# One weight slot traded for four expert-row slots, with trunk tiles sharing space

### What does this kernel compute?

```python
def layer(h, mem):
    a = rmsnorm(h, g_mix)
    proj = a @ w_in                       # latents q 384, kv 256, rope 32; retention q, k, v, gate 4 x 512
    o_mla = causal_attention(rmsnorm(c_q) @ w_uq, rmsnorm(c_kv) @ w_ukv, k_pe)
    o_ret = silu(r_g) * groupnorm(chunkwise_retention(r_q, r_k, r_v))
    h = h + concat(o_mla, o_ret) @ w_o
    a = rmsnorm(h, g_xattn)
    h = h + cross_attention(a @ w_xq, rmsnorm(mem, g_mem) @ w_xkv) @ w_xo
    t = rmsnorm(h, g_ffn)                 # expert mixer: 8 heads, 128 x 128 product keys
    q = t @ w_pq
    top_s, top_i = top_k(q . sub_keys, 16)            # both halves of each head
    best_s, best_c = top_k(top_s[0] + top_s[1], 16)   # 16 of 256 pairs
    expert = i1 * 128 + i2
    act = gelu(u_experts[expert] . t)
    h = h + sum_k softmax(best_s)_k * act_k * v_experts[expert]_k
    return rmsnorm(h, g_final)
```

### What was edited?

The weight ring has three slots in place of four, and `rows` has 17 in place of 13. The space for that comes from the weight slot and from `scratch`, which is half as large: the latents (`mp`) now lie in columns of `mix`, their transposes and the retention tiles in `probs` and `probs_t`. `kv_space` joins the row ring at fetch 296 (280 before) and `xkv_space` at fetch 500 (471 before). Both first memory products of the first group stand before its first block; before, one stood before each block, and the order of the chunks follows. The other edits allow groups of one block; the groups stay `((0, 1), (2, 3))`, for which they give the same plan.

```diff
-W_SLOTS = 4
-ROWS = 13
+W_SLOTS = 3
+MEM_FIRST = 1 if len(GROUPS[0]) == 1 else 2
+ROWS = 17
 X_UNTIL = 300
-KV_FROM = 280
-XKV_FROM = 471
+KV_FROM = 296
+XKV_FROM = 500
...
-SCRATCH = 3840
+SCRATCH = 1920
...
-        out += memory[:1] + [(g, "uq", 0), (g, "uq", 1), (g, "ukv", 0)] + memory[1:]
+        out += memory[:MEM_FIRST] + [(g, "uq", 0), (g, "uq", 1), (g, "ukv", 0)] + memory[MEM_FIRST:]
...
-        mp = cut(GMAX, QR + KVR + ROPE)
-        lora_t = cut(5, P)
+        mp = mix[:, :, D - (QR + KVR + ROPE):]
+        lora_t = probs[:, 1:3, :].rearrange("p a b -> p (a b)")[:, 0:5 * P].rearrange("p (c n) -> p c n", c=5)
...
         ret_in = cut(3, 4 * RD)
-        ret_qk = cut(3, 2 * RD)
-        ret_qk_t = cut(2, 2 * RD)
-        ret_s = cut(2, RD)
-        ret_kz = cut(2, RD)
         ret_gate = cut(3, RD)
+        flat = probs[:, :, :].rearrange("p a b -> p (a b)")
+        ret_qk = flat[:, 0:6 * RD].rearrange("p (a b) -> p a b", a=3)
+        ret_s = flat[:, 6 * RD:8 * RD].rearrange("p (a b) -> p a b", a=2)
+        ret_kz = flat[:, 8 * RD:10 * RD].rearrange("p (a b) -> p a b", a=2)
+        ret_qk_t = probs_t[:, :, 256:512]
...
-        rest = cut(2, KEYS)
-        square = cut(D)
+        rest = probs_t[:, 0, 0:2 * KEYS].rearrange("p (a b) -> p a b", a=2)
+        square = flat[:, 0:D]
...
-                    if g == 0:
-                        memory_product(j)
+                    if g == 0 and j == 0:
+                        for n in range(MEM_FIRST):
+                            memory_product(n)
...
-                        if g == 0 and b == blocks[-1] and h < 2 * XH - 2:
-                            memory_product(h + 2)
+                        if g == 0 and b == blocks[-1] and h < 2 * XH - MEM_FIRST:
+                            memory_product(h + MEM_FIRST)
```

More of the change, by code:

```diff
@@ L187 @@
 LATE = (0, 1, 2, 3, 5, 7, 9, 11)
-assert all(len(g) == 2 for g in GROUPS)
+assert all(len(g) <= 2 for g in GROUPS[:-1])
 def row_spaces():
@@ L247, in places_of, with share @@
     kinds = (["mp"] * 3 + (["pre"] * 2 + ["mla"] * H) * nb + ["ret"] * (RH * nb) + ["gap"] * 3 + ["add"] * 4
-             + ["gap"] + ["x"] * (XH * nb) + ["gap"] + ["add"] * 4 + ["gap"] * 2 + ["choose"] * (4 * PH))
-    return kinds + ["late"] * PH if g == len(GROUPS) - 1 else kinds
+             + ["gap"] + ["x"] * (XH * nb) + ["gap"] + ["add"] * 4 + ["gap"] * 2 + ["choose"] * ((nb + 2) * PH))
+    return kinds + ["late"] * (PH * (nb - 1)) if g == len(GROUPS) - 1 else kinds
 def step_plan():
-    places = [[(g, i, SHARES[kind]) for i, kind in enumerate(places_of(g))] for g in range(len(GROUPS))]
+    def share(g, kind):
+        return SHARES[kind] * (len(GROUPS[g]) / 2 if kind in ("mp", "add") else 1)
+    places = [[(g, i, share(g, kind)) for i, kind in enumerate(places_of(g))] for g in range(len(GROUPS))]
     starts = [places_of(g).index("choose") + 3 for g in range(len(GROUPS))]
@@ L282, in late_plan, with key_slot @@
     last = len(GROUPS) - 1
-    out = {(g + 1, i): (h, GROUPS[g][1]) for g in range(last) for h, i in enumerate(LATE)}
+    out = {(g + 1, i): (h, GROUPS[g][1]) for g in range(last) if len(GROUPS[g]) == 2 for h, i in enumerate(LATE)}
     first = places_of(last).index("late")
-    out.update({(last, first + h): (h, GROUPS[last][1]) for h in range(PH)})
+    out.update({(last, first + j * PH + h): (h, b) for j, b in enumerate(GROUPS[last][1:]) for h in range(PH)})
     return out
+def key_slot(h, b):
+    blocks = next(g for g in GROUPS if b in g)
+    j = b - blocks[0]
+    return 1 + h + PH * (j - 1) if j else 0
 class Signal:
@@ L377, in cut @@
                                 **dict(zip(names, shape)))
-        mp = cut(GMAX, QR + KVR + ROPE)
-        lora_t = cut(5, P)
+        mp = mix[:, :, D - (QR + KVR + ROPE):]
+        lora_t = probs[:, 1:3, :].rearrange("p a b -> p (a b)")[:, 0:5 * P].rearrange("p (c n) -> p c n", c=5)
         k_cat = cut(H, QK)
         q_cat = cut(H, QK)
-        q_t = scratch[:, GMAX * (QR + KVR + ROPE):][:, 0:H * P].rearrange("p (h n) -> p h n", h=H)
+        q_t = scratch[:, 0:H * P].rearrange("p (h n) -> p h n", h=H)
         rot_a, rot_b = probs_t[:, 0, 0:256], probs_t[:, 1, 0:256]
@@ L391, in build_trunk @@
         ret_in = cut(3, 4 * RD)
-        ret_qk = cut(3, 2 * RD)
-        ret_qk_t = cut(2, 2 * RD)
-        ret_s = cut(2, RD)
-        ret_kz = cut(2, RD)
         ret_gate = cut(3, RD)
+        flat = probs[:, :, :].rearrange("p a b -> p (a b)")
[3 more added lines that the diff above has]
+        ret_qk_t = probs_t[:, :, 256:512]
         at[0] = 0
         xq_t = cut(2, 2, GMAX * P)
-        rest = cut(2, KEYS)
-        square = cut(D)
-        key_s = sb("key_s", [P, 1 + PH, 2, TOPK])
-        key_i = sb("key_i", [P, 1 + PH, 2, TOPK], U32)
+        rest = probs_t[:, 0, 0:2 * KEYS].rearrange("p (a b) -> p a b", a=2)
+        square = flat[:, 0:D]
+        key_s = sb("key_s", [P, 1 + PH * (GMAX - 1), 2, TOPK])
+        key_i = sb("key_i", [P, 1 + PH * (GMAX - 1), 2, TOPK], U32)
         hit = sb("hit", [P, 2, TOPK, TOPK])
@@ L820, in _ @@
                                 hook(g)
-            for _ in range(PH):
+            for _ in range(PH * (len(GROUPS[-1]) - 1)):
                 hook(len(GROUPS) - 1)
@@ L1012, in _ @@
                          lora_std)
-                    if g == 0:
-                        empty_memory(j)
+                    if g == 0 and j == 0:
+                        for n in range(MEM_FIRST):
+                            empty_memory(n)
                     for i, n in ((0, 3), (1, 2)):
@@ L1055, in _ @@
                             empty(tl, probs_t[:, i % 2, 0:(b + 1) * P], tl.ap[:, 0:(b + 1) * P])
-                        if g == 0 and b == blocks[-1] and h < 2 * XH - 2:
-                            empty_memory(h + 2)
+                        if g == 0 and b == blocks[-1] and h < 2 * XH - MEM_FIRST:
+                            empty_memory(h + MEM_FIRST)
                         if h < H:
@@ L1150, in _ @@
                         gates(h - 1, blocks[0])
-                        for _ in range(3):
+                        for _ in range(nb + 1):
                             hook(g)
-            for _ in range(PH):
+            for _ in range(PH * (len(GROUPS[-1]) - 1)):
                 hook(len(GROUPS) - 1)
@@ L1275, in hook @@
                     h, b = late[(g, place[0])]
-                    choose_pairs(h, b, 1 + h)
+                    choose_pairs(h, b, key_slot(h, b))
                 place[0] = place[0] + 1 if (g, place[0] + 1) in plan else 0
@@ L1518, in _ @@
                     hook(g)
-                    choose_keys(h, blocks[1], 1 + h)
-                    hook(g)
-            for _ in range(PH):
+                    for b in blocks[1:]:
+                        choose_keys(h, b, key_slot(h, b))
+                        hook(g)
+            for _ in range(PH * (len(GROUPS[-1]) - 1)):
                 hook(len(GROUPS) - 1)
@@ L1525, in heads @@
                 for n in range(first, last):
+                    if n % PH == 0:
+                        expert_tokens(n // PH)
                     for step in range(HEAD_STEPS):
                         expert_step(n, n // PH, step)
-            expert_tokens(NBLK - 1)
             heads(loop_from, FINAL_FROM)
```

### Where does the old version spend its time?

One profiled execution on the slowest core, in us unless ns is written; L12 is line 12 of the kernel. 1 busy time (PEld: TensorE's weight loads), 2 busy tenths in 40 slices (PEclk: granted clock), 3 DMA queues, 4 the chain that ended last, 5 costly groups with the idle time before them and its releaser, 6 DMA issues.

```text
span 1876.3 us, 16659 instructions
## 1 busy us (share of the span) xinstructions
PE 1296.2 (69%) x4534; PEld 834.8 (44%) x4534; DVE 1307.4 (70%) x2774; ACT 400.5 (21%) x1029; POOL 1008.4 (54%) x1030
## 2 busy tenths in 40 slices
PE   7799899846568768789688896477556554344433
PEld 6588778724235334466456564243332222111111
DVE  1202312488888886777876877789779999977776
ACT  4422211211112324322212312112112210000201
POOL 0000000076663666766676773677667777777773
PEclk9899899978788879899899998787787777777777
DMA  6232232399987989999999999999989999999997
GB/s 222 86 139 112 90 112 90 138 400 388 341 305 267 344 330 400 419 385 421 420 406 420 420 421 376 378 376 420 355 334 379 405 398 387 419 420 420 419 420 300
DMA packets 166284, 623.10 MB, mean 332 GB/s; under 512 B 23216, under 2 KB 23472, under 8 KB 157232
## 3 DMA queue, kind: packets, MB, share of 16 engines
q0 software_dynamic: 147744, 537.99, 72.4%
q1 hardware_dynamic: 18448, 84.06, 11.8%
HBM read 619.88 MB, written 2.10 MB: 331 GB/s over the span
## 4 chain that ended last, share of the span: by engine, by line
PE 40%; DVE 39%; DMA 8%; issue 6%; ACT 4%; POOL 4%; POOLq 0%; DVEq 0%; ACTq 0%; SPq 0%
DVE rows L1246 13%; PE psum L517 13%; PE psum L581 6%; PE psum L595 6%; DVE kv_space L1246 4%; PE psum L717 4%; DVE h_sb L1261 4%; DMA rows<-in_u_experts,expert 3%; POOL rows L1577 2%; DMA rows<-in_v_experts,expert 2%; PE psum L546 2%; PE psum L611 2%; PE psum L620 2%; DVE xkv_space L1246 1%; DVE psum L1261 1%
## 5 line engine op out<-in xcount | busy, mean ns | idle before, releaser
L1577 POOL DMA_INDIRECT rows<-in_u_experts,expert x346 | 347.0, 1003 | 574.4 <-DVE expert L1351 402.3
L517 PE MATMUL psum<-rows,diag 128*128 128x512 f32 x812 | 405.9, 649 | 272.6 <-ACT diag L933 264.2
L1246 DVE CUSTOM_DVE_ANT_0 rows<-rows,psum 128x1024 f32<-128x1024 f32 x346 | 406.0, 1217 | 15.1 <-DMA rows<-in_u_experts,expert 11.6
L1577 POOL DMA_INDIRECT rows<-in_v_experts,expert x339 | 328.0, 967 | 147.2 <-issue 75.9
L517 PEld LDWEIGHTS psum<-rows,diag 128*128 128x128 f32 x812 | 163.6, 208 | 482.5 <-issue 247.8
L517 PE MATMUL psum<-kv_space,diag 128*128 128x512 f32 x236 | 122.5, 665 | 100.4 <-ACT diag L933 97.6
L595 PE MATMUL psum<-a_t,w_ring 128*128 128x256 f32 x768 | 174.9, 388 | 4.5 <-DVE a_t L1209 4.5
L595 PEld LDWEIGHTS psum<-a_t,w_ring 128*128 128x128 f32 x768 | 149.2, 195 | 30.3 <-issue 9.8
L581 PE MATMUL psum<-w_ring,a_t 128*128 128x256 f32 (+1 forms) x704 | 150.3, 374 | 0.9 <-DVE a_t L1209 0.6
L581 PEld LDWEIGHTS psum<-w_ring,a_t 128*128 128x128 f32 x704 | 131.1, 192 | 21.4 <-issue 4.9
L1261 DVE SCALAR_TENSOR_TENSOR h_sb<-rows,pick_w,h_sb 128x1024 f32<-128x1024 f32 x99 | 127.3, 1285 | 4.8 <-DMA rows<-in_v_experts,expert 0.8
(11 more groups left out here) (161 smaller groups left out, 1643.9 us busy)
## 6 DMA issues: line engine op xcount, KB each, us to landing
w_ring<-in_w SPq DMA_DIRECT2D x70, 1024.0 KB, 7.2
rows<-in_u_experts,expert POOLq DMA_INDIRECT x346, 7.0
rows<-in_v_experts,expert POOLq DMA_INDIRECT x339, 7.6
w_ring<-in_w SPq DMA_DIRECT2D x4, 576.0 KB, 4.6
h_sb<-in_x SPq DMA_DIRECT2D x4, 512.0 KB, 6.0
out<-h_sb SPq DMA_DIRECT2D x4, 512.0 KB, 6.9
kv_space<-in_v_experts,expert POOLq DMA_INDIRECT x105, 8.2
kv_space<-in_u_experts,expert POOLq DMA_INDIRECT x99, 7.4
```

The lines of the kernel that those rows point to most:

```text
L517: ins = pe.matmul(banks[SUM_BANK + i][:, :], diag[:, (turn_no - 1) % DIAGS, :], ring[s][:, i * 512:(i + 1) * 512], start=start, stop=stop)
L1246: nc.vector.tensor_tensor_reduce(out=ring[s], in0=ring[s], in1=t_psum, scale=1.0, scalar=0.0, op0=ALU.mult, op1=ALU.add, accum_out=dots[:, ...
L1577: nc.gpsimd.indirect_dma_start(ring[s], None, table[0], bass.IndirectOffsetOnAxis(ap=expert[:, head, k:k + 1], axis=0)).then_inc(row_in[s] ...
```

### How fast was the old version?

| | |
|---|---|
| time, median of 3 runs | 1878.86 us (1877.82 to 1883.77) |
| profiled execution, its own time | 1878.29 us |
| its span | 1876.3 us |
| busy PE / DVE / ACT / POOL | 1296.2 / 1307.4 / 400.5 / 1008.4 us |
| bytes of the queue that fetches expert rows | 537.99 MB |
| chain that ended last | PE 40%, DVE 39%, DMA 8%, issue 6%, ACT 4%, POOL 4% |

### Faster or slower?

The kernel needs nearly the same time, 0.37% less.

The changed kernel takes 1873.87 us (median of 10 runs, 1871.05 to 1876.24) against 1878.82 us before (1877.82 to 1887.6, 10 runs). The ratio is 0.9963, 95% interval 0.9953 to 0.9974: 0.37% faster. The ratio is taken over all executions and is not the quotient of the two medians, which is 0.9974: the ten times before lie near 1878 us (six) or between 1881 and 1888 us (four), and their median falls among the lower ones. The profiled execution has a span of 1870.2 us against 1876.3 us, so its 6.1 us can be followed through the two traces.

What follows compares the result with a forecast made beforehand. Before 375 us TensorE's dense chain was taken as the limit, then DVE's fixed order, with DMA binding the last stretch. 1878.9 - 5 (rows) + 6.6 (weight slot) + 2 (order) gave about 1882 us, range 1866 to 1893.

Steps and rivals of the forecast that it cites:

- a loss of 8.6 us ahead of the first fetch: Before the first expert rows are asked for: 6.6 us for three weight slots plus 2 us for the moved memory product.
- That the consumers don't wait for rows before the last stretch: Expert part from about 375 us: DVE hardly waits for rows, so four more slots cannot speed up earlier stretches.
- The gain at the end: Last, transfer-bound stretch: transfers stand four rows further ahead, about 1.3 us each at 406 GB/s, so about 5 us off.
- The weight slot: Retention heads, first group: second chunk needed 5.0 us after asking, lands in 7.2; 2.2 us at three heads, 6.6 us.
- The order of the memory products: First group: the second product no longer covers the second block's wait for its normalized latents, an estimated 2 us.
- The later openings of the two spaces: Row ring: opening the two other spaces later shifts the 5 us gain at the end by little.
- The strongest way to the faster side: First-group chunks land in about 5 us, weight cost vanishes, deeper ring removes row waits: about 1865 us; faster, chance 0.24.

### Why was the prediction wrong?

The forecast was no clear change, 1882 us, by a loss of 8.6 us ahead of the first fetch and a gain of 5 us at the end. The kernel went 0.37% the other way, to 1873.87 us.

Two steps of the forecast failed, and together they turned its sign. It charged 6.6 us to the third weight slot, which cost nothing that the runs can tell; without that term the sum would have been 1875.9 us. And it gave the row slots nothing ahead of the last stretch, where they won 3.4 us. Between the forecast's sum, +3.6 us, and the -6.1 us of the profiled executions lie 9.7 us: 3.9 in the loss ahead of the first fetch (8.6 forecast, 4.7 measured at the first expert head), 3.4 in the middle, 2.0 at the end, and 0.4 between the first head and the middle.

**The main cause of the gain is the four row slots, at two places where the transfers hold the consumers.** With the slots put back to 13 in the changed kernel and all else kept, it took 1.0019 of the time before (1883.88 us); with 17 it takes 0.9963 (1873.87 us). The slots alone are worth 0.0056, an estimated 10.5 us; the rest of the change costs about 4 us (0.0019). With 17 slots and the old openings, timed on the same chip as the 13, the median was 1874.58 us, 9.3 us below theirs, and the times of the two don't overlap.

- **That the consumers don't wait for rows before the last stretch: this step failed.** I had read the list of waits over the whole run, in which each single line is small (11.6 us at most, apart from the last stretch's), and put them all at the end. Cut to 1104 to 1165 us, four lines sum to 7.2 us (2.8 + 2.4 + 1.2 + 0.8), at the end of a second, earlier stretch of 411 and then 416 GB/s. The changed kernel has 0.3 us there, and gains 3.4 us between two neighbouring expert heads (of 32, with 32 fetches each). Most of the rest of the 6.9 us came back as a longer wait of DVE for TensorE, 5.3 in place of 1.3 us. With 13 slots that step is 0.0 us, with 17 slots and the old openings -3.3 us.
- **The gain at the end: mechanism right, size off.** Transfers four rows further ahead when the last stretch begins, four rows of time off the end. The trace shows exactly that: 837 in place of 833 instructions of GpSimd at the same point of the work, the GELU of expert head 25, and 52.0 in place of 57.8 us of DVE's waits for rows behind it. The term was 5 us; the trace gives 7.0 us, and again 7.0 us in the kernel that opens the four slots only at fetch 600. Four rows at the measured 1.28 us are 5.1 us. From 1550 to 1600 us, DMA moved 402 GB/s in place of 392, which is 0.5 MB or about one row more; that may be 1.3 us of the rest. The remainder stays open.
- **The weight slot: the largest cost term, 6.6 us, was not there; this step failed too.** I had set the 7.2 us of a chunk's landing (a chunk is up to 1 MB of weights), a median over the whole run, against the 5.0 us that the first group's retention leaves. In that stretch the chunks are asked for in pairs, 0.4 us apart. The first of each pair, the one that is needed in the 5.0 us, landed in 4.7 to 4.8 us, the second in 6.7 to 8.3 us. So the room was just enough, by 0.2 us. TensorE's weight loads waited 0.2 us in all from 146 to 215 us, and its products there still start 8.56 us apart (once 8.59), as before. In the second group, where I had counted 0 to 3 us, TensorE waited 3.3 and 1.8 us for chunks, and no expert head came later for it.
- **The order of the memory products: the wait was seen, but the term was sized at 2 us, and the clock was left out.** Moving the second product ahead of the first block uncovers 3.35 us of waiting for DVE. It also takes away the dense product that had brought the granted clock from 0.50 back to 0.99 before 81 us; now the clock stays at 0.50 until the 12 matmuls behind the wait are running, and these take 5.51 us in place of 4.11. 5.5 us are lost there and 4.3 us of them reach the first fetch. In the kernel before with that move alone, the time was 1.0017 of the time before, an estimated 3.2 us.
- **The later openings of the two spaces: small, as said.** Undone in the changed kernel, they leave a ratio of 0.9962 in place of 0.9963.
- **The strongest way to the faster side that the forecast had named**, 1865 us, held what the forecast missed, a landing of about 5 us in the first group and fewer waits for rows. It went further than the kernel did, since it left out what the order of the products costs.

The clock as measured fits the Trainium skill: "TensorE: Matmul & The Clock Gate", section "What's actually happening", states that the array is throttled by default and that activity releases it, between 1.2 and 2.4 GHz. The trace agrees: the granted clock is 0.50 from 66 to 89 us, through the small attention products and the wait, and 1.00 from 90 to 92 us, behind the start of the dense products at 86.75 us; the same 12 matmuls of 384 columns took 5.51 us over that change and 4.11 us at 1.00.

From 1690 to 1850 us DMA moves 420 GB/s at a share of 1.03 in both kernels. The Trainium skill's "DMA: Bandwidth & Descriptors", section "Specifications", gives a fabric ceiling of 435 GB/s and about 358 GB/s per core for HBM, which it works out as half of a stack's 716 GB/s. By the second figure a row of 0.52 MB would be an estimated 1.46 us. With one core at work the rows here come from HBM at 420 GB/s, above the second figure and 3% below the first, so in this case the second is not the limit.

### What carries over to other kernels?

Four more slots in this prefetch ring paid at two places, 3.4 us at one and 7.0 us at the other, each at or in a stretch in which DMA moved over 410 GB/s; four rows are 5.1 us. An estimate for another kernel can start from that: the new slots' number of transfers for each such stretch. That it holds elsewhere is not shown. Look for these stretches in the slices of GB/s, and sum the consumers' waits for transfers inside each, as a list over the whole run hides several small lines behind one another. Compare the landing of a transfer with the time it has in the stretch itself, not by the median of a run whose later parts are saturated. When a smaller ring forces another order of work, cost that order by itself: here it took about 3 us, and the smaller ring nothing that these runs can tell.

### What was not expected of the hardware?

A chunk of 1 MB landed in 4.7 to 4.8 us when it was the first of a pair, in a stretch with a DMA share of 0.29, and in 6.7 to 8.3 us when it was the second, asked for 0.4 us later; the median of the run is 7.2 us before and 7.6 us after. The wait of TensorE cost 3.35 us and the low clock 1.4 us more for the product behind it, but the clock had been low for 15 us when the wait began: a dense product that is moved away can take the higher clock with it. And in the tail the profile puts one wait of 20.5 us of TensorE down to a row of the second table, where the kernel before has 0.6 us:

```profile
PE psum L529 <- DMA xkv_space<-in_v_experts,expert: 20.5, 1, 20.5
```

It is no cost of the change. In the kernel before, TensorE's long waits of this stretch (1575 to 1690 us) are all put down to ScalarE's diagonals, and TensorE is busy for 57.6 us of it, against 62.2 us in the changed kernel:

```profile
PE psum L517 <- ACT diag L933: 75.7, 4, 23.6
```

And with 13 slots, where the tail gains 0.5 us, the same kind of wait stands at 19.1 and 20.5 us, and beside them a wait of TensorE for ScalarE's diagonals of 23.6 us. Thirteen slots, 1575 to 1690 us:

```profile
PE psum L529 <- ACT diag L946: 36.1, 2, 23.6
PE psum L529 <- DMA kv_space<-in_v_experts,expert: 22.1, 4, 20.5
PE psum L529 <- DMA rows<-in_v_experts,expert: 20.2, 3, 19.1
```
